# Conv taps, gate stores and the scaling of the scan output moved to other places in a fused transformer and scan block

## What was changed

In every scan group the taps that stood in one batch ahead of the backward states (14, in the last group 30) and between them (6 or 1, after three of the four) become 8 (in the last group 4) behind each of the four. In the last group the decay-row loads come after the gate copies, GpSimd's masks after its sums, and the low parts of `y` are made at other places. ScalarE's copy of each scan output tile out of PSUM is dropped: VectorE takes the tile and multiplies by the norm's scale in the same instruction, and GpSimd no longer multiplies the second gate by that scale. TensorE's first output product is put ahead of the last turn of `y`.

```diff
--- before.py
+++ after.py
@@ -1022,8 +1022,8 @@
                     last = nc.tensor.matmul(PS[:, 6 + i, 0:HT], ones, acc[:, lo:hi], start=True, stop=True)
                 fill(last, tag)
 
+            scan_out(0, 0)
             turn_y(GROUPS - 1, NC - 1)
-            scan_out(0, 0)
             scan_out(1, 0)
             scan_out(0, 1)
             scan_out(1, 1)
@@ -1579,12 +1579,10 @@
                 for c, (t0, n) in enumerate(CHUNKS):
                     if c >= 2:
                         decays(g, c)
-                    if g == GROUPS - 1 and c + 2 < NC:
-                        fr_load(g, c + 2)
                     gates_out((g, c))
                     if c % 2 == 1 and g < GROUPS - 1:
                         conf_gate(2 * g + CONF_AHEAD + c // 2)
-                    if g < GROUPS - 1 and c + 2 < NC:
+                    if c + 2 < NC:
                         fr_load(g, c + 2)
                     if g == GROUPS - 1 and c < QB:
                         for k in range(3 * c, 3 * c + 3):
@@ -1603,22 +1601,12 @@
             for k in range(3 * QB, 16):
                 squared_output(k)
                 y_high(k)
-            def scan_copy(m):
-                got(act, ("so", m))
-                b = bank(("so", m))
-                free(A(tok(MG[:, m, :], T2), PS[:, b:b + 2, 0:HT], ACT.Copy), ("so", m))
-
-            for p in range(4, 7):
+            for p in range(4, 8):
                 tail_split_high(p)
-            scan_copy(0)
-            tail_split_high(7)
-            scan_copy(1)
             nc.scalar.preload_act_table_set("natural_log_exp_and_others")
             inverse_root("ny", (6, 7), T2, YROOT, 1 / INNER)
-            for m in (2, 3):
-                tail_split_high(2 * m + 4)
-                tail_split_high(2 * m + 5)
-                scan_copy(m)
+            for p in range(8, 12):
+                tail_split_high(p)
             act.wait_ge(S("conf_tap"), DT * CONF_TAPS)
             act.wait_ge(S("gates_out"), 16 * LOOP_GATES)
             act.dma_start(G2, gate_dram[DT:LOOP_GATES].rearrange("a p n -> p a n")).then_inc(S("g2_back"), 16)
@@ -1627,23 +1615,19 @@
                 if k >= 3:
                     act.wait_ge(S("squares_added"), ADDS["lnv"] + k - 2)
                 A(RS[:, :] if k == 0 else GT[:, 1, :] if k % 2 else LSQ, CACC[:, k, :], ACT.Square).then_inc(S("sq_ready"), 1)
-            for m in (4, 5):
-                tail_split_high(2 * m + 4)
-                tail_split_high(2 * m + 5)
-                scan_copy(m)
+            for p in range(12, 16):
+                tail_split_high(p)
             inverse_root("lnv", (6, 7), T2)
             for k in range(DT):
                 act.wait_ge(S("ln_scaled"), k + 1)
                 A(CACC[:, k, :], CACC[:, k, :], ACT.Silu, bias=pcol("ln_b", k)).then_inc(S("conf_ready"), 1)
             tail_split_high(16)
             tail_split_high(17)
-            scan_copy(6)
             act.wait_ge(S("weights_used"), TAIL_USED + DT)
             for k in range(DT):
                 act.wait_ge(S("conf_ready"), k + 1)
                 A(UH[:, k, :], CACC[:, k, :], ACT.Copy).then_inc(S("x_high"), 1)
             tail_split_high(18)
-            scan_copy(7)
             act.wait_ge(S("g2_back"), 16)
             for m in range(DT):
                 A(G2[:, m, :], G2[:, m, :], ACT.Sigmoid).then_inc(S("g2_ready"), 1)
@@ -2032,6 +2016,11 @@
                 dve.wait_ge(S("x_high"), MERGED_X + m + 1)
                 V_.tensor_tensor(MGL[:, m, :], MG[:, m, :], XH[:, m, :].bitcast(F32), SUB).then_inc(S("x_low"), 1)
 
+            def scan_out(m):
+                got(dve, ("so", m))
+                b = bank(("so", m))
+                free(V_.tensor_tensor(tok(MG[:, m, :], T2), PS[:, b:b + 2, 0:HT], tok(YROOT, T2), MUL), ("so", m))
+
             def chunk_taps(g, c):
 
                 if g < GROUPS - 1:
@@ -2060,7 +2049,6 @@
                     if g > 0 and t == 0:
                         gate_y(g - 1, NC - 1)
 
-                some_taps(14 if g < GROUPS - 1 else 30, 2 * g + 2)
                 for s, c in enumerate(range(NC - 1, 0, -1)):
                     t0, n = CHUNKS[c]
                     got(dve, ("sb", g, c))
@@ -2076,7 +2064,7 @@
                         ins = V_.tensor_tensor(dst, dst, PS[:, 6, :], ADD)
                     free(ins, ("sb", g, c))
                     dve.wait_ge(*freed(("sb", g, c)))
-                    some_taps((6 if g < GROUPS - 1 else 1) * (s < 3), 2 * g + 2)
+                    some_taps(8 if g < GROUPS - 1 else 4, 2 * g + 2)
                 for c, (t0, n) in enumerate(CHUNKS):
                     i = NC * g + c
                     F = FR[i % 2]
@@ -2093,6 +2081,9 @@
                     if c > 0:
                         gate_y(g, c - 1)
                     chunk_taps(g, c)
+                    if g == GROUPS - 1 and c >= 3:
+                        for k in range(4 * (c - 3), 4 * (c - 3) + 4):
+                            y_low(k)
                     dve.wait_ge(S("xd_ready"), i + 1)
                     yc = YC[0:n, :]
                     yh = yc.rearrange("p (h w) -> p h w", h=GH)
@@ -2130,12 +2121,10 @@
                             ins = V_.tensor_tensor(st, st, PS[:, 6, :], ADD)
                         free(ins, ("sf", g, c))
                         dve.wait_ge(*freed(("sf", g, c)))
-                    if g == GROUPS - 1 and c >= 3:
-                        for k in range(4 * (c - 3), 4 * (c - 3) + 4):
-                            y_low(k)
+                    if g == GROUPS - 1 and c == NC - 1:
+                        tail_split_low(0)
+                        tail_split_low(1)
             gate_y(GROUPS - 1, NC - 1)
-            tail_split_low(0)
-            tail_split_low(1)
             for k in range(8, 3 * QB):
                 y_low(k)
             tail_split_low(2)
@@ -2150,8 +2139,16 @@
             dve.wait_ge(S("conf_tap"), DT * CONF_TAPS)
             V_.tensor_tensor(RS[:, :], RS[:, :], CACC[:, DT - 1, :], ADD).then_inc(S("ln_steps"), 1)
             tail_split_low(6)
-            for p in range(7, 12):
-                tail_split_low(p)
+            tail_split_low(7)
+            dve.wait_ge(S("roots"), 4)
+            scan_out(0)
+            scan_out(1)
+            tail_split_low(8)
+            tail_split_low(9)
+            scan_out(2)
+            tail_split_low(10)
+            tail_split_low(11)
+            scan_out(3)
             got(dve, "lnm")
             mean = GT[:, 0, :]
             free(V_.tensor_scalar(tok(mean, T2), PS[:, 6:8, 0:HT], 1.0 / D, None, MUL), "lnm")
@@ -2170,16 +2167,22 @@
                     add_log_square(k - 1)
             add_log_square(DT - 1)
             dve.wait_ge(S("ln_steps"), DT + 1)
-            for p in range(12, 16):
-                tail_split_low(p)
+            scan_out(4)
+            tail_split_low(12)
+            tail_split_low(13)
+            scan_out(5)
+            tail_split_low(14)
+            tail_split_low(15)
             dve.wait_ge(S("roots"), 5)
             for k in range(DT):
                 V_.scalar_tensor_tensor(CACC[:, k, :], CACC[:, k, :], pcol("ln_g", k), RS[:, :], MUL, MUL).then_inc(S("ln_scaled"), 1)
+            scan_out(6)
             tail_split_low(16)
             tail_split_low(17)
             for k in range(DT):
                 dve.wait_ge(S("x_high"), CONF_X + k + 1)
                 V_.tensor_tensor(HX[:, k, :], CACC[:, k, :], UH[:, k, :].bitcast(F32), SUB).then_inc(S("x_low"), 1)
+            scan_out(7)
             tail_split_low(18)
             tail_split_low(19)
             for m in range(DT):
@@ -2189,7 +2192,7 @@
                 b = bank(("co", m))
                 free(V_.tensor_tensor(tok(G1[:, m, :], T2), tok(G1[:, m, :], T2), PS[:, b:b + 2, 0:HT], MUL), ("co", m))
                 dve.wait_ge(*freed(("co", m)))
-                dve.wait_ge(S("scan_gated"), 2 * m + 2)
+                dve.wait_ge(S("scan_gated"), m + 1)
                 V_.tensor_tensor(MG[:, m, :], MG[:, m, :], G1[:, m, :], ADD).then_inc(S("merged"), 1)
                 if m >= 1:
                     merged_low(m - 1)
@@ -2416,24 +2419,21 @@
                         else:
                             got(pool, ("sb", g, 1))
                         scaled(XW[:, c % 2, :], g, c, n, W2[0:n, c, h8], "xwf_ready")
-                    if c + 2 < NC:
-                        masked(g, c + 2)
                     if g == GROUPS - 1:
                         if c < 3:
                             add_ln(c + 1)
                         if c < QB:
                             for k in range(3 * c, 3 * c + 3):
                                 add_y(k)
+                    if c + 2 < NC:
+                        masked(g, c + 2)
             for k in range(3 * QB, 16):
                 add_y(k)
             for u in range(4, DT - 1):
                 add_ln(u)
-            pool.wait_ge(S("roots"), 4)
             for m in range(DT):
+                pool.wait_ge(*freed(("so", m)))
```

(3 more changed lines are left out.)

## What the kernel has to compute

```python
u = rms_norm(h, w_norm_mix)                    # 528 tokens: 16 meta tokens and 512
proj = u @ w_in
c = conf_a * sigmoid(conf_g)                   # branch 1: 31-tap depthwise convolution
c = silu(layer_norm(depthwise_conv(c, w_conf_dw, b_conf_dw)))
branch_conf = c @ w_conf_out
xbc = silu(depthwise_conv(xbc, w_ssm_conv))    # branch 2: 7 taps, then a scan
y = bidir_ssd(xs, dt_raw, ..., Bs, Cs, d_skip) # forward and backward, chunks of 128 tokens
y = rms_norm(y * silu(z), w_ssm_norm)          # the norm's scale is one number per token
branch_ssm = y @ w_ssm_out
gates = sigmoid(proj[..., OFF_GATE:])
merged = gates[..., :D] * branch_conf + gates[..., D:] * branch_ssm
h = h + merged @ w_out
```

## Baseline

| | |
|---|---|
| median of 3 runs | 2653.54 us (2651.39 to 2654.78) |
| the profiled execution's own time | 2653.54 us |
| its span in the trace | 2651.6 us |
| PE busy | 2519.7 us (95%) |
| DVE busy | 1095.1 us (41%) |
| ACT busy | 820.7 us (31%) |
| POOL busy | 362.0 us (14%) |
| chain that ended last | PE 77%, DVE 8%, DMA 7%, ACT 4% |

### Profiler output for the unedited kernel

The page is one execution under the profiler, slowest core; times in us unless marked ns, Lnnn a source line. Parts: engine busy times, 40 slices in busy tenths (PEclk is TensorE's granted clock), DMA queues, the critical chain, the costliest instruction groups (busy, mean ns, idle before and its releaser), DMA issues.

```text
span 2651.6 us, 42599 instructions
## 1 busy us (share of the span) xinstructions
PE 2519.7 (95%) x18335; PEld 1569.7 (59%) x18335; DVE 1095.1 (41%) x1506; ACT 820.7 (31%) x1361; POOL 362.0 (14%) x423
## 2 busy tenths in 40 slices
PE   8998899999889999999879979999999999999996
PEld 6755468888779898989769963333333333333332
DVE  4335456665439898885374540111111111111111
ACT  3255544444345555453355330000000000000001
POOL 0034012112102222122330300000000000000000
PEclk9999999999999999999889989999999999999998
DMA  5100168878745454646423549999999999999993
GB/s 207 69 32 1 43 235 299 287 284 291 260 164 195 146 197 139 211 130 207 122 96 125 220 148 406 397 400 399 396 393 400 394 402 396 395 396 395 397 407 121
DMA packets 129718, 676.36 MB, mean 255 GB/s; under 512 B 19300, under 2 KB 52068, under 8 KB 100228
## 3 DMA queue, kind: packets, MB, share of 16 engines
q1 hardware_dynamic: 56624, 554.81, 53.6%
q0 software_dynamic: 25632, 88.49, 9.9%
q10 hardware_dynamic: 47284, 30.42, 4.3%
HBM read 618.55 MB, written 55.12 MB: 254 GB/s over the span
## 4 chain that ended last, share of the span: by engine, by line
PE 77%; DVE 8%; DMA 7%; ACT 4%; issue 2%; POOL 1%; ACTq 1%; POOLq 0%; DVEq 0%
PE PS L1125 38%; PE PS L815 11%; PE PS L997 4%; DMA arena<-w_proj 3%; PE PS L761 3%; PE PS L757 3%; PE PS L758 3%; PE PS L1002 2%; DMA ring<-ssd_sums 2%; ACT ring L1498 1%; PE PS L661 1%; PE PS L612 1%; PE PS L608 1%; PE PS L609 1%; DMA gate_sums<-ring 1%
## 5 line engine op out<-in xcount | busy, mean ns | idle before, releaser
L1125 PE MATMUL PS<-expert_ring_low,U 128*32 128x512 f32 x4608 | 509.9, 594 | 0.9 <-DVE U L2253 0.9
L1125 PE MATMUL PS<-expert_ring_high,U 128*32 128x512 f32 x4608 | 504.8, 592 | 0.0
L815 PE MATMUL PS<-XH,RINGF 128*128 128x264 f32 x2304 | 395.7, 290 | 6.4 <-ACT ring L1454 5.2
L1125 PEld LDWEIGHTS PS<-expert_ring_high,U 128*32 128x32 f32 x4608 | 148.0, 110 | 336.9 <-issue 335.9
L1125 PEld LDWEIGHTS PS<-expert_ring_low,U 128*32 128x32 f32 x4608 | 146.2, 110 | 333.0 <-issue 331.9
L815 PEld LDWEIGHTS PS<-XH,RINGF 128*128 128x128 f32 x2304 | 327.5, 191 | 14.9 <-issue 6.8
L815 PE MATMUL PS<-UH,RINGF 128*128 128x264 f32 x1152 | 236.1, 288 | 0.0
L2265 DVE TENSOR_TENSOR H<-H,PS 128x512 f32<-128x512 f32 x32 | 22.0, 688 | 439.5 <-PE PS L1125 424.0
L2005 DVE SCALAR_TENSOR_TENSOR H<-arena,par,H 128x528 f32<-128x528 f32 x240 | 186.7, 821 | 1.3
L815 PEld LDWEIGHTS PS<-UH,RINGF 128*128 128x128 f32 x1152 | 182.1, 192 | 0.0
L1701 ACT ACTIVATE H<-PS 128x512 f32<-128x512 f32 x32 | 19.1, 597 | 458.0 <-PE PS L1125 458.0
(11 more groups left out here) (349 smaller groups left out, 3692.8 us busy)
## 6 DMA issues: line engine op xcount, KB each, us to landing
expert_ring_low<-w_experts SPq DMA_DIRECT2D x96, 2048.0 KB, 11.6
expert_ring_high<-w_experts SPq DMA_DIRECT2D x96, 2048.0 KB, 11.5
arena<-w_proj POOLq DMA_DIRECT2D x72, 512.0 KB, 5.4
projection_low_parts<-PREL POOLq DMA_DIRECT2D x72, 512.0 KB, 4.2
ring<-w_proj SPq DMA_DIRECT2D x72, 512.0 KB, 3.7
RINGF<-projection_low_parts SPq DMA_DIRECT2D x72, 512.0 KB, 4.6
ring<-w_gu SPq DMA_DIRECT2D x11, 2048.0 KB, 9.7
ring<-ssd_sums ACTq DMA_DIRECT2D x32, 512.0 KB, 8.4
```

The lines of the kernel that those rows point to most:

```text
L815: last = nc.tensor.matmul(PS[:, banks[i], 0:HT], w[:, k, :], x[:, k, lo:hi], start=start, stop=stop)
L1125: mm = nc.tensor.matmul(PS[QUAD * t:QUAD * t + QUAD, bank, :], stat(t), move(t), start=start, stop=stop)
```

## Timing with the edit

Slower: a run takes 1.4% more time than it did.

| | before | after |
|---|---|---|
| median, us | 2652.47 (2643.68 to 2654.78) | 2687.10 (2683.64 to 2687.67) |
| ratio of the times | | 1.0144, 95% interval 1.0127 to 1.0161 |
| span of the profiled execution, us | 2651.6 | 2686.5 |

The change makes the kernel slower by 34.6 us between the medians. They are of four runs each; thirteen runs of the changed kernel are on record, from 2683.64 to 2696.56 us with a median of 2688.31. Beside four of the five experiments the kernel before had a median of 2656.63 us, against which the difference is 30.5 us.

The account below looks back on a forecast made before the run. The prediction took TensorE (PE) to set the end where the change acts. First three groups +15, last group -6, tail +10 and clock restarts +2 gave +21 us: 2674 us, 8 times in 10 between 2660 and 2686.

Parts of the forecast that it names:

- 5 us for each of the first three groups: First three scan groups: TensorE waits 4.3 us for the chunk product, row load slips 5.5; +15 us in all.
- the load of the decay rows slipping by 5.5: Second scan group, chunk 0: the decay-row load goes out 5.5 us later because of the added taps.
- two added taps: Ahead of the last backward state: two more taps take 1.39 us, besides 5.55 for the eight behind it.
- the slack of 2.6 us: Second group, chunk 0: the chunk product starts 2.6 us after the decay product ends, which shortens TensorE's wait.
- all such restarts: Whole kernel: restarts of TensorE at a lower clock add perhaps 2 us.
- -8 us by the order of gates and row loads: Last group: gates copied out before the wait to load decay rows; earlier stores give back about 8 us.
- +2 by four taps: Last group: four taps ahead of chunk 0 cost 2 us, leaving -6 us for the group.
- +10 us, by leftover taps ahead of the release of PSUM banks: Tail: VectorE frees the scan output's banks behind 17 more leftover taps and the splits, so TensorE waits; +10 us.
- The earlier output product of TensorE and GpSimd's halved gating: Both save nothing that the end waits for, since the low parts of y still come last.

## Review

### Why the prediction was right in direction and too small

**The main cause.** The change is slower because it puts eight conv taps on VectorE between the last backward state of each of the first three scan groups and the decay product that TensorE's first chunk product waits for. With that one batch moved ahead of the first state and all else of the change kept, the kernel took 2666.79 us instead of 2687.10, so 20.3 of the 34.6 us came back. In the traces the three groups took 403.7 us before, 429.5 with the change and 406.4 with the batch moved, and TensorE's waits for this product in them fell from 18.4 to 2.7 us. With all the taps put back where they were, and the rest of the change kept, the kernel took 2648.00 us against 2656.63 us of the kernel before.

**The step that failed: 5 us for each of the first three groups.** The forecast had TensorE waiting 4.3 us for the first chunk product of a group, and the load of the decay rows slipping by 5.5. The mechanism was right and its size was not: the groups lost 9.5, 7.8 and 8.5 us, 25.8 us in all against a forecast of 15. The second group shows the two parts that were too small.

- The decay product came 8.7 us late, not 6.9. The forecast counted two added taps once, ahead of the last state. But the batches behind all of the first three states grew by two taps, and VectorE, which works in order, shows no idle time between them. Behind the first state this cost nothing: with six taps before and eight after, VectorE went on to the second state 9.7 us after TensorE's first. Behind the second it cost 1.3 us and behind the third 2.0, so the last state was already 3.3 us late. Eight taps took 5.52 us behind the second and the last state, as forecast, and 6.32 us behind the third, where a GpSimd operation of 1.43 us ran beside them. With the slack of 2.6 us, which the forecast read rightly, TensorE's wait was 6.06 us and not 4.3.
- The clock fell. Behind that wait the granted clock was 0.50, which is 1.2 GHz, where it was 1.00 before; the chunk product took 3.67 instead of 1.89 us and the next state product 2.02 instead of 1.08 us. By TensorE's first product of chunk 1 the lateness had grown from 6.2 to 10.3 us. The forecast set 2 us aside for all such restarts of the whole kernel; this one alone cost some 4. The Trainium skill ("TensorE: Matmul & The Clock Gate", section "HAM oscillation — how this bites in real kernels") describes that waits between bursts of matmuls send TensorE back to half rate, so that the next burst starts slow. The trace agrees: 0.50 behind a wait of 6.06 us, and 0.91 us of waiting, with the batch moved, left the chunk product at 2.00 us. No run took the clock away from the wait, so their shares are read from the trace alone.

Part of the lateness was made up again. A wait of 2.33 us in chunk 1 of the kernel before had gone, and with it a stretch at a granted clock of 0.50 behind it; in chunk 2 new waits took some of that back, and 7.8 us stayed. The load of the decay rows slipped by 7.25 us and not 5.5, but in chunk 1 TensorE waited for nothing: the row load was not what held up the group.

**Slack.** The forecast held that VectorE had 2.6 us to give at this place. This was right: with three taps, 2.13 us, behind the last state of the kernel before, the time stayed within its interval (ratio 0.9990, 0.9973 to 1.0007). The cost is not proportional to the taps; it begins where the slack ends.

**The last group: -8 us by the order of gates and row loads, +2 by four taps.** In the last group the change lets ScalarE copy the gates out before it waits to load decay rows. The sign was right, and the size as far as it is known. The kernel before with this order alone, and GpSimd's masks behind its sums, took 2645.40 us against 2652.28, 6.9 us less (ratio 0.9978, 0.9960 to 0.9997); by the traces, last group and tail together became 12.2 us shorter, though single traces differ by a few us there. ScalarE no longer stands behind a row load that waits for VectorE while a gate is ready, so the stores start earlier, and the wait of 11.34 us for a store became one of 3.76 us for PE. TensorE's waits in this group for VectorE's gating of `y` fell from 19.1 to 9.7 us. The 2 us for the four taps ahead of chunk 0 were too few: TensorE's wait for the decay product there grew from 1.39 to 5.18 us.

**The tail: +10 us, by leftover taps ahead of the release of PSUM banks.** The mechanism was right, and the size near. TensorE waited 7.62 us for VectorE's release of the first output tile. Giving only the last group its taps back, the time went from 2663.77 to 2648.00 us, by 15.8 us; the forecast had 14 us for the tail, chunk 0 of the last group and the restarts together. That VectorE frees the banks does no harm by itself: with 14 instead of 31 taps ahead of it, TensorE did not wait there.

**The sum.** From the last group's first state to the end of the tail the traces differ by 4.8 us, where the forecast had 6 us including the restarts. That they are so close is in part luck, as a gain and a loss, each known to a few us only, stand against each other. The forecast of 2674 us fell short of 2687.10 us by 13.1 us, and the time lay just above the range. Of these, 10.8 us are the one term of the three groups; the rest is smaller than the 4.2 us between the two medians of the kernel before (2652.47 and 2656.63 us). The range was too narrow for a term that repeats three times: an error of 3.6 us in one group is 10.8 us in the sum. The earlier output product of TensorE and GpSimd's halved gating were not tried alone; all parts other than the taps gained 8.6 us together, and the order alone 6.9, which their intervals do not tell apart.

### What to carry to other kernels

Filler work on an in-order engine belongs where the engine would wait anyway, ahead of what arrives late (here VectorE idled 12.52 us ahead of the first state once the taps had gone from there), and not behind the last arrival of a chain that the bound engine waits for. Before moving it, read the slack at that place (the end of the producer against the start of its consumer, here 2.6 us), add up every batch on the way, and multiply by the number of repeats. Price a wait of TensorE of several us higher than its length: here 6.06 us of waiting became up to 10.3 us of lateness, as the products behind it ran at half the clock, and 7.8 us stayed at the end of the group.

### What was not expected of the hardware

Taps took longer beside GpSimd. In the kernel before, behind the first state of the second group, six taps took 7.89 us beside three operations of GpSimd, and behind the next state 4.16 us:

```profile
964.14 7.89 DVE L2005 SCALAR_TENSOR_TENSOR H<-arena,par,H 128x528 f32<-128x528 f32 x6
964.15 1.03 POOL L2360 TENSOR_TENSOR arena<-arena,ring 128x512 f32<-128x512 f32 x1
965.15 2.13 POOL L2390 TENSOR_SCALAR_AFFINE_SELECT ring<-ring 128x1024 f32<-128x1024 f32 x2
...
974.24 4.16 DVE L2005 SCALAR_TENSOR_TENSOR H<-arena,par,H 128x528 f32<-128x528 f32 x6
```

The Trainium skill ("SBUF — State Buffer", section "Who interferes with whom") says that a VectorE instruction with two SBUF inputs contends with a GpSimd instruction that reads SBUF, that the ports the two share are an exclusive lock, and that the order of issue decides which one blocks. A tap reads two SBUF tensors, and the excess here, 3.73 us, is close to the 3.16 us that the GpSimd operations shown took. The changed kernel agrees in sign only: at the same place eight taps took 7.86 us instead of 5.52, an excess of 2.34, while GpSimd's two masks alone took 3.07 us. No run took GpSimd away, so this cause is not shown. At this place both kernels had it, and the second state began equally late in both; but it made the batches hard to size from one row.
